# Band masks as a minimum on VectorE, a lag of four tiles, and a reordered weight ring, in a two-layer diffusion backbone on eight cores

### Which function is being tuned?

```python
def _band_mask(nblk, T):
    ...
    return (jnp.abs(kpos - qpos) <= WINDOW) & (kpos >= 0) & (kpos < T)

def _attend(q, k_ctx, v_ctx, sink, k_lat=None, v_lat=None):
    ...
            s_ctx = jnp.einsum('bqhgd,bkhd->bhgqk', qj, kc)
            s_band = jnp.where(mj[None, None, None], jnp.einsum('bqhgd,bkhd->bhgqk', qj, kj), NEG_INF)
            p = jax.nn.softmax(jnp.concatenate([s_ctx, s_band, sink_logit], axis=-1), axis=-1)
            return (jnp.einsum('bhgqk,bkhd->bqhgd', p[..., :n_ctx], vc)
                    + jnp.einsum('bhgqk,bkhd->bqhgd', p[..., n_ctx:n_ctx + 3 * ATTN_BLOCK], vj))

def _conv_ffn(h, lp):
    u = h @ lp['ffn_w_up']
    u = _dwconv(u, lp['ffn_conv_w'], lp['ffn_conv_b'], FFN_CONV // 2)
    g, v = jnp.split(u, 2, axis=-1)
    return (jax.nn.gelu(g, approximate=True) * v) @ lp['ffn_w_down']

def _layer(x, mod, lp, ctx):      # mod = SiLU(cond) @ w_mod[l] + b_mod[l]
    sh1, sc1, g1, sh2, sc2, g2 = jnp.split(mod, N_MOD, axis=-1)
    y, cache = _mixers(x * (1 + sc1) + sh1, lp, ctx)     # attention, RG-LRU, conformer conv, merge, w_out
    x = _layer_norm(ALPHA * x + g1 * y, lp['ln1_g'], lp['ln1_b'])
    f = _conv_ffn(x * (1 + sc2) + sh2, lp)
    x = _layer_norm(ALPHA * x + g2 * f, lp['ln2_g'], lp['ln2_b'])
```

### Which lines change?

The identity matmuls that add the mask are gone. The mask table holds a cap now, huge where a key is in reach and 0 where it is not, and VectorE takes the minimum of the exps and the cap, in place, in the blocks of a band tile that need it; its program for a unit is laid out anew around these cuts. The values follow the scores by four tiles instead of three. In the ring `up` tile 0 stands ahead of the modulation tiles 10 and 11. The loads of the next layer's query weights and of its context, and layer 0's load of the RG-LRU's weights, have other places in GpSimd's program.

```diff
-NEGM = -30000.0
+CAP = 3.0e38
...
         names += [(("out", l, j), 8, 512) for j in range(2)]
+        names += [(("up", l, 0), 8, 512)]
         names += [(("mod", l, j), 8, 512) for j in range(ATT_MOD, 12)]
-        names += [(("up", l, j), 8, 512) for j in range(11)]
+        names += [(("up", l, j), 8, 512) for j in range(1, 11)]
...
-    LAG = 3
+    LAG = 4
...
-            pe.wait_ge(ld["mask"], 0)
             for kb, jl, jh, off in parts:
                 n = (jh - jl + 1) * 128
                 for e_ in range(2):
-                    pe.matmul_shared(ps[:, e_, off:off + n], kT[own[e_], ver[e_], kb * 128:(kb + 1) * 128],
+                    ins = pe.matmul_shared(ps[:, e_, off:off + n], kT[own[e_], ver[e_], kb * 128:(kb + 1) * 128],
                                      qT[own[e_], c, jl * 128:(jh + 1) * 128], start=(off == 0))
-            for kb, jl, jh, off in parts:
-                far = [j for j in range(jl, jh + 1) if j != kb]
-                mo = ((kb + 1) % 2) * 256 + (0 if far[0] < kb else 128)
-                for e_ in range(2):
-                    blocks = ps[:, e_, off:off + (jh - jl + 1) * 128].rearrange("p (j t) -> p j t", t=128)[:, far[0] - jl:far[-1] - jl + 1:2, :]
-                    ins = pe.matmul_shared(blocks, identb[:], maskb[:, mo:mo + 128 * len(far)], start=False)
...
             pe.wait_ge(vaug_ok, (l, 1))
+            pe.wait_ge(cut_ok, (l, gi))
...
-            if gi < NT and ti >= NTU - MODS_PER_UNIT:
-                pe_unit_mod(pe, l, u, ti - (NTU - MODS_PER_UNIT))
+            if gi < NT and ti >= LAG:
+                pe_unit_mod(pe, l, u, ti - LAG)
...
-        for u in range(8):
+        dve.wait_ge(ld["mask"], 0)
+        for u in range(9):
+            if u < 8:
+                dve_cut(dve, l, u, 1)
+            if u > 0:
+                dve_heads(dve, l, u - 1)
+            if u == 8:
+                dve_xlb(dve, l, 0)
+            if u < 8:
+                dve_cut(dve, l, u, 3)
+            if u > 0:
+                dve.wait_ge(grp, ("T", l, u - 1))
+                dve.tensor_copy(attnT[:, (u - 1) // 2, tsl((u - 1) % 2)], turned(l, u - 1)).then_inc(by_dve, ("T", l, u - 1))
+            if u < 8:
+                dve_cut(dve, l, u, 5)
             if u < 6:
                 dve_rope(dve, l, "q%d" % (1 + u // 2), u % 2)
-            if l > 0:
+            if l > 0 and u < 8:
...
-            dve_heads(dve, l, u)
-            if u == 7:
-                dve_xlb(dve, l, 0)
-            dve.wait_ge(grp, ("T", l, u))
-            dve.tensor_copy(attnT[:, u // 2, tsl(u % 2)], turned(l, u)).then_inc(by_dve, ("T", l, u))
+
+    def dve_cut(dve, l, u, ti):
+        gi = u * NTU + ti
+        dve.wait_ge(by_act, ("S", l, gi))
+        for kb, jl, jh, off in att_tiles[gi][3][1]:
+            far = [j for j in range(jl, jh + 1) if j != kb]
+            mo = ((kb + 1) % 2) * 256 + (0 if far[0] < kb else 128)
+            p = pt[gi % NPT][:, :, off:off + (jh - jl + 1) * 128].rearrange("p e (j t) -> p e j t", t=128)[:, :, far[0] - jl:far[-1] - jl + 1:2, :]
+            values, caps = bass.broadcast_tensor_aps(p, maskb[:, mo:mo + 128 * len(far)].rearrange("p (e j t) -> p e j t", e=1, t=128))
+            ins = dve.tensor_tensor(values, values, caps, ALU.min)
+        ins.then_inc(cut_ok, (l, gi))
...
-            pool.dma_start(lruw[:], lruw_d[l]).then_inc(ld["lruw"], l)
-            if l > 0:
+                pool.dma_start(lruw[:], lruw_d[l]).then_inc(ld["lruw"], l)
...
             for j in range(4, ATT_MOD):
                 pool_use(pool, ("mod", l, j))
+                if l == 0 and j == 5:
+                    pool.dma_start(lruw[:], lruw_d[l]).then_inc(ld["lruw"], l)
...
                 if c % 2 == 0:
                     pool_use(pool, ("up", l, c // 2))
+                if c == 16 and l + 1 < DEPTH:
+                    pool_queries(pool, l + 1)
...
             if l + 1 < DEPTH:
-                pool_context(pool, l + 1)
-                pool_queries(pool, l + 1)
                 for j in range(4):
                     pool_use(pool, ("mod", l + 1, j))
             pool_use(pool, ("dn", l, 4))
+            if l + 1 < DEPTH:
+                pool_context(pool, l + 1)
             pool_proj_ln(pool, l, "2", "dn", (("dn", l, 5), ("dn", l, 6), ("dn", l, 7)))
...
-        m[:, 2 * odd] = np.where(after, 0.0, NEGM)
-        m[:, 2 * odd + 1] = np.where(before, 0.0, NEGM)
+        m[:, 2 * odd] = np.where(after, CAP, 0.0)
+        m[:, 2 * odd + 1] = np.where(before, CAP, 0.0)
```

More of the change, by code:

```diff
@@ L449, in build_program @@
     rope_ok = sig("rope_ok")
+    cut_ok = sig("cut_ok")
     rot_ok = sig("rot_ok")
```

### Where does the old version spend its time?

One profiled execution on the slowest core, in us unless ns is written; L12 is line 12 of the kernel. 1 busy time (PEld: TensorE's weight loads), 2 busy tenths in 40 slices (PEclk: granted clock), 3 DMA queues, 4 the chain that ended last, 5 costly groups with the idle time before them and its releaser, 6 DMA issues.

```text
span 1225.7 us, 19888 instructions; the slowest of 8 cores (1210.1 to 1225.7 us)
## 1 busy us (share of the span) xinstructions
PE 1114.7 (91%) x7106; PEld 527.4 (43%) x7106; DVE 731.8 (60%) x1170; ACT 640.2 (52%) x722; POOL 251.1 (20%) x266
## 2 busy tenths in 40 slices
PE   0489989999997999997999998999999799999994
PEld 0246534444443444443444653444444344444441
DVE  0345465668558888761357646566755787787154
ACT  1148787854246664541236878775324655545133
POOL 4310011000022333351124001100003133333110
PEclk9999999999998999998999999999999888999998
DMA  9999426345947456549064981533593735552112
GB/s 139 220 170 158 88 60 116 67 89 91 198 91 115 81 108 112 93 73 163 2 112 80 204 179 45 116 78 78 106 200 73 130 70 93 96 109 48 24 44 94
DMA packets 56672, 129.08 MB, mean 105 GB/s; under 512 B 7488, under 2 KB 35712, under 8 KB 52608
## 3 DMA queue, kind: packets, MB, share of 16 engines
q0 software_dynamic: 40896, 98.97, 49.1%
q1 hardware_dynamic: 15680, 28.84, 7.7%
HBM read 202.69 MB, written 10.52 MB: 174 GB/s over the span
## 4 chain that ended last, share of the span: by engine, by line
PE 76%; DMA 9%; DVE 6%; issue 4%; ACT 3%; POOL 1%; SPq 1%; POOLq 0%; ACTq 0%; DVEq 0%
PE ps L153 70%; PE ps L156 6%; DMA sb_wsl<-w_mod 5%; DMA sb_wsl<-wts 4%; ACT sb_arena L162 2%; DVE sb_arena L165 2%; DVE sb_xT L165 1%; DVE sb_arena L171 1%; SPq L189 1%; ACT L162 1%; POOL sb_arena L165 1%; DVE sb_xT L171 0%; DMA sb_upad<-sb_confT 0%; PE ps L159 0%; DVE sb_arena L180 0%
## 5 line engine op out<-in xcount | busy, mean ns | idle before, releaser
L153 PE MATMUL ps<-sb_hT,sb_wsl 128*128 128x512 bf16 x2624 | 603.3, 388 | 26.9 <-DMA sb_wsl<-wts 17.8
L153 PEld LDWEIGHTS ps<-sb_hT,sb_wsl 128*128 128x128 bf16 x2624 | 259.5, 99 | 354.5 <-issue 82.9
L171 DVE SCALAR_TENSOR_TENSOR sb_arena<-ps,sb_vecs,sb_arena 128x1020 f32<-128x1020 f32 x176 | 220.6, 1273 | 58.9 <-ACT sb_arena L162 58.8
L162 ACT ACTIVATE sb_arena<-ps,sb_vecs 128x1024 f32<-128x1024 f32 x104 | 123.6, 1189 | 160.2 <-PE ps L153 78.8
L162 ACT ACTIVATE sb_arena<-ps 128x1024 bf16<-128x1024 f32 (+3 forms) x152 | 132.3, 911 | 62.5 <-PE ps L153 37.9
L171 DVE SCALAR_TENSOR_TENSOR sb_xT<-ps,sb_der,sb_xT 128x512 f32<-128x512 f32 x64 | 47.7, 749 | 139.2 <-PE ps L153 139.0
L162 ACT ACTIVATE sb_arena<-ps,sb_hbm 128x512 f32<-128x512 f32 x96 | 65.4, 687 | 111.3 <-PE ps L153 80.1
L162 ACT ACTIVATE sb_arena<-sb_xT 128x512 bf16<-128x512 f32 x64 | 40.3, 630 | 148.2 <-DVE sb_xT L171 131.9
L189 POOL DMA_DIRECT2D sb_wsl<-wts x67 | 37.4, 558 | 356.6 <-PE ps L153 311.7
L165 DVE TENSOR_TENSOR sb_xT<-sb_xT,sb_arena 128x512 f32<-128x512 f32 x160 | 106.4, 719 | 3.7 <-DVE sb_arena L171 0.5
L162 ACT ACTIVATE sb_arena<-sb_arena 128x1024 bf16<-128x1024 f32 (+2 forms) x88 | 84.4, 972 | 12.3 <-DVE sb_arena L168 6.3
(11 more groups left out here) (120 smaller groups left out, 1190.3 us busy)
## 6 DMA issues: line engine op xcount, KB each, us to landing
sb_wsl<-wts POOLq DMA_DIRECT2D x31, 1024.0 KB, 10.1
sb_wsl<-w_mod POOLq DMA_DIRECT2D x24, 1024.0 KB, 15.9
sb_wsl<-wts POOLq DMA_DIRECT2D x26, 768.0 KB, 9.6
sb_upad<-sb_confT SPq DMA_DIRECT2D x128, 71.3 KB, 2.5
sb_arena<-wts POOLq DMA_DIRECT2D x8, 704.0 KB, 13.0
sb_wsl<-wts POOLq DMA_DIRECT2D x8, 704.0 KB, 11.0
sb_xT<-x POOLq DMA_DIRECT2D x8, 512.0 KB, 34.4
sb_xT<-x SPq DMA_DIRECT2D x8, 512.0 KB, 13.1
```

The costliest lines, as they stand in the source:

```text
L153: return Ins(self.e and self.e.matmul(out, lhsT, rhs, start=start, stop=stop))
L162: return Ins(self.e and self.e.activation(out=out, in_=in_, func=func, **kw))
L171: return Ins(self.e and self.e.scalar_tensor_tensor(out=out, in0=in0, scalar=scalar, in1=in1, op0=op0, op1=op1))
```

### How fast was the old version?

| | |
|---|---|
| time, median of 3 | 1232.33 us (1230.99 to 1289.72) |
| the profiled execution | 1227.27 us; span of its slowest core 1225.7 us |
| spans of the 8 cores | 1210.1 to 1225.7 us |
| busy, share of the span | TensorE 91%, VectorE 60%, ScalarE 52%, GpSimd 20% |
| chain of waits that ended last | TensorE 76%, DMA 9%, VectorE 6%, issue 4%, ScalarE 3% |
| TensorE's waits for weight loads | 40.4 us for `w_mod` tiles in 5 waits, 17.8 us for `wts` tiles in 4 waits |
| longest stretch of TensorE in the chain, layer 0 | 150.12 us, 672 matmuls (the feed-forward part, from 383.66 us) |

### What did the forecast say?

TensorE bounds the attention units, busy 7.87 of 8.00 us. 1232 - 6 (attention) - 4.5 (modulation tile 3) + 10 (modulation tile 11) + 18 (up tile 2) = about 1249 us, 8 times in 10 between 1236 and 1260.

### Faster or slower?

Slower: a run takes 1.4% more time than it did.

The changed kernel takes 1248.63 us (median of 4 runs, 1247.44 to 1249.89) beside 1231.66 us before (median of 4): 1.0141 times the time, with a 95% interval of 1.0121 to 1.0161. The slowest core of the profiled execution went from 1225.7 to 1246.2 us; the mean of the eight cores went from 1219.5 to 1238.9.

A forecast was written before the change was run, and what follows sets the result against it.

The forecast's parts named there:

- Modulation tile 11: Ring, ahead of the feed-forward part: its later load delays the sums and second half's LayerNorm some 5 us, 10 in two layers.
- the prediction's other outcome: Both ring waits stay hidden by quick loads and LayerNorm slack, all 12 us of masks come back: about 1217 us.
- Up tile 2: Feed-forward part: issued behind two gate products, so TensorE waits almost a whole load, about 9 us, 18 in two layers.
- Attention: Attention units: without mask matmuls about 12 us of TensorE leave, but not all comes back; 6 us off.
- The step on VectorE: Attention units: five minimums in each, about 2 us, ahead of which the query rotation and head division wait.
- Modulation tile 3 of layer 1: Context and query loads leave its front, where the wait was 5.11 us: 4.5 us off.

### Why was the prediction right, and which of its terms were off?

**The main cause.** The kernel became 1.4% slower because the new order of the weight ring makes two loads late in each layer. With the old order put back in the changed kernel it took 0.9923 times the time of before (0.9893 to 0.9954) instead of 1.0141 times; between the two lie 2.2%, some 27 us. The new order alone, put into the kernel before, took 1.0276 times its time (1.0204 to 1.0349, from two runs). The minimums on VectorE in place of the mask matmuls, the lag of four and the moved loads together make the kernel faster.

**Modulation tile 11.** The prediction read that moving up tile 0 ahead in the ring leaves modulation tile 11 to the call that GpSimd makes only behind its third pair sum of the second half, while TensorE needs that tile ahead of its last LayerNorm sums, and priced the delay at 10 us in two layers. After the change the load left at 369.71 us, landed in 10.3 us though the queue had been idle, and TensorE waited 7.88 us for it. The stretch of modulation 10 and 11 grew by 7.0 and 6.8 us. Part comes back, as up tile 0 is no longer waited for: with the call for up tile 2 made early, so that only this wait was left, the feed-forward stretches were 1.8 and 0.9 us shorter than with the old ring order on the same chip. The net price is thus about 11 us by the stretches, and some 9 us by the times of the same two kernels (0.9996 and 0.9923 times the kernel before). That the LayerNorm would hide the wait, as the prediction's other outcome had it, is refuted: with the load of tile 11 issued one pair sum earlier as well, the stretch fell from 9.8 to 4.8 and 4.2 us, and cores 0 to 3, on which both were read, ended 11.6 us earlier.

**Up tile 2.** The prediction read that the ring now stops at up tile 1 ahead of the feed-forward part, that up tile 2 leaves behind two gate products, just when TensorE wants it, and put 9 us on each layer for the wait alone. The load left at 412.18 us and TensorE waited 8.02 us. With that call moved ahead of the first gate product the changed kernel was as fast as the kernel before, 0.9996 times (0.9984 to 1.0008) instead of 1.0141 times: 1.45%, some 18 us, as forecast. On one chip, its feed-forward stretches were 9.3 and 8.3 us shorter, 17.6 in all, than those of the kernel before with the new order alone. The size is in part luck: the wait was shorter than forecast, and the clock, which the prediction left out, added to it. The windows below, of the changed kernel's core 2, give the length, the busy times of TensorE, its weight loads, VectorE, ScalarE and GpSimd, and then the granted clock:

```profile
396.00:412.00 16.00, 15.89 (x74) 7.27 (x75) 14.76 (x21) 10.94 (x10) 4.02 (x2) 1.00 0.01 1
412.00:422.30 10.30, 2.31 (x11) 0.86 (x10) 7.13 (x12) 4.48 (x4) 4.50 (x6) 0.76 0.76 126
422.30:432.20 9.90, 9.82 (x33) 3.96 (x35) 2.17 (x4) 1.33 (x2) 0.00 (x0) 0.73 1.03 148
...
418.00:419.00 1.00, 0.00 (x0) 0.00 (x0) 0.96 (x2) 0.00 (x0) 0.89 (x1) 0.50 0.88 164
425.00:426.00 1.00, 1.00 (x4) 0.29 (x2) 0.00 (x0) 0.00 (x0) 0.00 (x0) 0.50 0.79 98
428.00:429.00 1.00, 1.00 (x6) 0.42 (x5) 0.00 (x0) 0.38 (x1) 0.00 (x0) 1.00 0.99 131
```

Ahead of the wait the clock is 1.00, which is 2.4 GHz. It falls to 0.50, 1.2 GHz, while TensorE stands still. Behind the wait TensorE is busy all the time at 0.73 on the mean, at 0.50 first and at 1.00 later, and 32 matmuls take 9.86 us, 0.31 each, where 87 at full clock ahead of the wait took 19.37, 0.22 each. So the wait of 8 us draws almost 3 more after it. The Trainium skill says of this, in TensorE: Matmul & The Clock Gate, Part 1, What's actually happening, that "the default state is throttled, and activity releases the throttle"; the last three windows agree.

**Attention.** The prediction took 12 us of mask matmuls off TensorE and expected 6 of them to come back; 7.3 did, 5.5 in layer 0 and 1.8 in layer 1. The 12 does not follow from its rows, as 224 blocks at 64 ns at most make 14; measured on core 0, TensorE's busy time in a unit fell from 7.99 to 7.38 us, some 10 us in 16 units. A unit went from 8.12 to 7.8 us. The step on VectorE did not hold as it was put: the prediction saw the gain held back by the minimums. With the minimums and TensorE's waits for them left out, a unit took 7.70 us instead of 7.81, so they are nearly free.

A part of what did not come back went to TensorE's clock, of which the prediction says nothing. Of the seven stretches from copy to copy in layer 0, none had a granted clock below 1.00 on any core before, nor with the new ring order alone. After the change four of the eight cores had one or three of them at 0.71 to 0.90, and with the minimums left out six cores had such ones. That is why the attention stretches of that run, 65.5 and 63.9 us against 64.2 and 63.5, can't price the minimums. One such unit of the changed kernel on core 2, and four windows in it:

```profile
110.45:121.34 10.89, 8.52 (x110) 5.02 (x108) 5.95 (x19) 6.94 (x8) 0.55 (x1) 0.84 1.13 169
...
111.00:112.00 1.00, 0.27 (x11) 0.20 (x8) 1.00 (x4) 1.00 (x1) 0.00 (x0) 1.00 1.03 166
112.00:113.00 1.00, 0.00 (x0) 0.00 (x0) 1.00 (x2) 0.02 (x1) 0.00 (x0) 1.00 0.93 161
...
114.00:115.00 1.00, 0.77 (x9) 0.34 (x8) 0.00 (x0) 0.92 (x2) 0.40 (x1) 0.50 1.02 144
...
117.00:118.00 1.00, 1.00 (x13) 0.54 (x12) 0.00 (x0) 0.90 (x1) 0.00 (x0) 1.00 1.05 150
```

TensorE stood still for 1.78 us from 111.27 us on, waiting for nothing that the profile shows; then the clock was at 0.50 for a while, and the unit took 10.89 us, where the like unit took 8.1 to 8.4 on the cores at full clock. Taken over the eight cores, such units lengthen layer 0's attention by some 1.6 us, an estimate from each one's length against the median of the like unit at full clock. What set off the standstill, and whether ScalarE (busy for 6.7 us of a unit), the later place of the query rotation, the head division or the lag of four keeps a unit at 7.7 us, was not tested.

**Modulation tile 3 of layer 1.** This term was off: 4.5 us of gain forecast, about 1.6 measured. The wait for the load did go (the stretch over modulation tiles 0 to 3 fell from 13.1 to 9.2 us), but GpSimd now issues the context loads between its last weight load and the pair sums that TensorE needs next, so TensorE waited 5.31 us for a pair sum (2.06 before, on core 0), and the stretch behind grew from 96.9 to 99.3 us. With the context loads moved behind the pair sums that wait was 2.27 us and the stretch 96.2 us. The prediction followed the load and not what GpSimd does in the time that was moved.

**The sum.** Forecast 1249 us, measured 1248.63. The mechanism of the loss was right, but a fit this close is luck: the gain at modulation tile 3 was too large by 3 us and that of attention too small by 1.3, the stretch up to layer 0's attention became 0.9 us shorter, which no term had, and the mean of the profiled cores rose by 19.4 us where the time of the slowest rose by 17. The other outcome that the prediction named, both ring waits hidden and all 12 us gained, would by its own terms be 1215.5 us and not 1217; neither wait was hidden.

### What carries over to other kernels?

Where loads go through a ring and are issued from an engine that has other work, it is the call that reaches a tile, and not its place in the ring alone, that sets when its load leaves: for each tile that moves, and for all behind it, find the instruction that now issues it and the one that needs it, and compare their times with a load's landing. Here one tile moved by two places cost 27 us, and a call made ahead of the first gate product instead of behind the second gave some 18 of them back. Work taken away from a wait has to be looked for at its new place: the loads that left one wait of 5.11 us stood in the next one, which grew from 2.06 to 5.31 us.

### What did the runs show of the hardware that was not expected?

A minimum of 256 bf16 elements on each of 128 partitions took 0.29 us on VectorE and one of 512 took 0.42 (means on core 2), so 256 more cost 0.13 us and some 0.15 us of either do not grow with the size. A sum of 512 f32 elements took 0.68 us; less the same 0.15 that is 0.53, twice the 0.27 that 512 bf16 elements add. The prediction's estimate of 2 us for the five minimums of a unit comes out at 1.5 to 1.7 (VectorE's busy time was 4.57 us in a unit without them and 6.05 with them). The Trainium skill's page VectorE: DVE Perf Modes, section The perf-mode tier table, has bf16 `tensor_tensor` at twice the f32 rate in SBUF; the 0.53 against 0.27 us agree with that, though the cap is read with a stride of zero over the pair of heads.
